# Initial loads of a diffusion-mixer layer: rotary tables issued after tiles 3 and 9, gate and second-head weights after tile pair six

## Chip, cores and metric

The kernel runs on one Trainium2 chip, as one program on 8 cores. Each core works on its own data and writes its own part of the output. The metric is the device time of the slowest core in microseconds. The median of three runs of the kernel before is 1244.4 us (1244.11 to 1258.07).

## What is computed

One layer of a hybrid backbone. Both branches read the same modulated input `h`:

```python
mod = silu(cond) @ w_mod + b_mod;  shift, scale, gate = split(mod, 3)
h = layernorm(x) * (1 + scale) + shift
proj = h @ w_in                                  # qa ka va za qr kr vr zr
oa = diff_attention(rope(qa), rope(ka) + context keys, va + context values, lam)
oa = (rmsnorm(oa) * subln_g * (1 - lam_init) * silu(za)) @ w_pa
orr = retention(qr, kr, vr, forward) + retention(..., backward)
orr = (layernorm(orr) * ret_gn_g * silu(zr)) @ w_pr
ga, gr = split(sigmoid(h @ w_gate + b_gate), 2)
out = (ga * oa + gr * orr) @ w_out
y = layernorm(alpha * x + gate * out) * ln_g + ln_b
```

A core holds 2560 tokens of width 1024: 512 context tokens, 1024 latent tokens of its own and 1024 of its partner's, which it needs for keys and values only. The rotary tables serve the 2048 latent tokens.

## The kernel before

Four stages follow one another on every engine: start, attention over 8 heads, retention over 8 heads, output. Within a stage each engine (PE, ACT, DVE, POOL) and the load queue of SP has its own list of instructions in program order; semaphores tie them together. The change touches only the start stage, in which the 2560 tokens are normalised, transposed and modulated, and head 0 is projected.

The start stage works on 20 tiles of 128 tokens (`g` = 0 to 19), in 10 pairs (`p` = 0 to 9). A tile goes this way: SP loads it into one of three buffers `XT` (L388); DVE takes its statistics (L553, L557); POOL works out 1/sqrt and the offset in four small steps (`root`, L430 to L436); ACT normalises it into `XN` (L476), which raises the semaphore `xn`; PE transposes it (L514); ACT (L485, six blocks of eight) and DVE (L583, two blocks) modulate a pair into `hTa` or `hTb`. SP may issue tile g once tile g-3 has been normalised (`wait_ge(s.xn, g - 2)`), so tile 8 is issued when tile 5 has been normalised, and so on. DVE, in pair p, modulates the pair, takes the statistics of tiles 2p+4 and 2p+5 and only then reads the projections ("units") of head 0.

The modulation itself comes from four blocks of `w_mod` (`wm`, issued first of all on POOL's queue), which PE multiplies at L524, 32 small products a block. No pair can be modulated before the fourth block is in: this is `mod_mm`, and after it `modT`. Until then tiles 0 to 3 are normalised and the tiles up to 6 are loaded.

Head 0 is projected in five bundles, after the pairs 2, 4, 6, 8 and 9 (`AFTER_PAIR`). The bundles behind pairs 4 and 6 need the first half of the rotary tables (columns 0 to 1023), those behind pairs 8 and 9 the second half. At the end of the stage PE multiplies the gate part of `w_mod` (L763, the buffers `wm[0]` and `wm[1]` loaded a second time), and DVE adds it to `gate_bc`. The weights of head 1, `WA[1]`, are first read by PE in the attention stage (L749 behind the first products).

There are three loading queues on the same 16 DMA engines. POOL's (software) carries everything that is cast to bf16: `wm`, `WA`, `ckT`, `cvb`. SP's (hardware) carries the tiles, the rotary tables and the 1 MB row block `gate_bc`. ACT's carries thirteen small constants at the start.

Of the kernel before, what the change touches and what calls it, by code (L numbers as in the profile page):

```python
# [380 lines left out]
def sp_start(nc, d, t, s):  # L381
    sp = nc.sync
    sp.dma_start(out=t.condT, in_=d.condT).then_inc(s.cond_ld, 16)
    sp.dma_start(out=t.ident, in_=d.ident).then_inc(s.id_ld, 16)
    for g in range(20):
        if g >= 3:
            sp.wait_ge(s.xn, g - 2)
        sp.dma_start(out=t.XT[g % 3], in_=d.xs[g * 128:(g + 1) * 128, :]).then_inc((s.x_ld0, s.x_ld1, s.x_ld2)[g % 3], 16)  # L388
        if g == 7:
            sp.dma_start(out=t.ropeC[:, 0:1024], in_=d.ropeC[:, 0:1024]).then_inc(s.rope_ld0, 16)  # L390
            sp.dma_start(out=t.ropeS[:, 0:1024], in_=d.ropeS[:, 0:1024]).then_inc(s.rope_ld0, 16)
        if g == 15:
            sp.dma_start(out=t.ropeC[:, 1024:2048], in_=d.ropeC[:, 1024:2048]).then_inc(s.rope_ld1, 16)
            sp.dma_start(out=t.ropeS[:, 1024:2048], in_=d.ropeS[:, 1024:2048]).then_inc(s.rope_ld1, 16)
    sp.dma_start(out=t.gate_bc, in_=d.bgrow).then_inc(s.row_ld, 16)
# [5 lines left out]
def load_wa(nc, d, t, s, h):  # L401
    v = d.wa[h].rearrange("(kt p) c -> p kt c", p=128)
    nc.gpsimd.dma_start(out=t.WA[h % 2], in_=v).then_inc((s.wa_ld0, s.wa_ld1)[h % 2], 16)


def pool_start(nc, d, t, s):
    pool = nc.gpsimd
    wv = d.wmod.rearrange("(kt p) c -> p kt c", p=128)
    wm_ld = (s.wm_ld0, s.wm_ld1, s.wm_ld2, s.wm_ld3)
    for blk in range(4):  # L410
        pool.dma_start(out=t.wm[blk], in_=wv[:, :, blk * 512:(blk + 1) * 512]).then_inc(wm_ld[blk], 16)
    load_wa(nc, d, t, s, 0)
    pool.memset(t.epsm, MOD_EPS).then_inc(s.memset, 1)
    pool.memset(t.eps2, LN_EPS).then_inc(s.memset, 1)
    pool.memset(t.mhalf2, -0.5).then_inc(s.memset, 1)
    pool.memset(t.zero1, 0.0).then_inc(s.memset, 1)
    pool.memset(t.lnb, math.log(0.125)).then_inc(s.memset, 1)
    pool.memset(t.kfar, 0.0).then_inc(s.memset, 1)
    pool.memset(t.CDf, 1.0).then_inc(s.memset, 1)
    pool.memset(t.cvb[:, :, :, 128:129], 1.0).then_inc(s.memset, 1)  # L420
    for i in range(2):
        pool.memset(t.vS[i][:, :, 128:129], 1.0).then_inc(s.memset, 1)
    pool.wait_ge(s.memset, MEMSETS)

    def root(g):
        u = g % 3
        pool.wait_ge(s.ln_stat, 3 * g + 3)
        if g >= 3:
            pool.wait_ge(s.xn, g - 2)
        pool.tensor_tensor(out=t.rsl[u], in0=t.mv[u][:, 1:2], in1=t.epsm, op=ALU.add).then_inc(s.ln_rs, 1)  # L430
        pool.wait_ge(s.ln_rs, 4 * g + 1)
        pool.tensor_tensor(out=t.rsl[u], in0=t.rsl[u], in1=t.mhalf2[:, 0:1], op=ALU.pow).then_inc(s.ln_rs, 1)
        pool.wait_ge(s.ln_rs, 4 * g + 2)
        pool.tensor_tensor(out=t.nbl[u], in0=t.mv[u][:, 0:1], in1=t.rsl[u], op=ALU.mult).then_inc(s.ln_rs, 1)
        pool.wait_ge(s.ln_rs, 4 * g + 3)
        pool.tensor_tensor(out=t.nbl[u], in0=t.zero1, in1=t.nbl[u], op=ALU.subtract).then_inc(s.ln_rs, 1)  # L436

    for g in range(4):
        root(g)
    pool.dma_start(out=t.ckT, in_=d.ckT.rearrange("h p j -> p h j")).then_inc(s.ck_ld, 16)  # L440
    for j in range(2):
        pool.dma_start(out=t.cvb[:, j, :, 0:128],
                       in_=d.cv[j * 128:(j + 1) * 128, :].rearrange("p (h v) -> p h v", h=8)).then_inc(s.cv_ld, 16)
    for p in range(10):
        for g in (2 * p + 4, 2 * p + 5):
            if g < 20:
                root(g)
        if p == 1:
            pool.wait_ge(s.mod_mm, 1)
            for hf in range(2):  # L450
                pool.dma_start(out=t.wm[hf], in_=wv[:, :, 2048 + hf * 512:2048 + (hf + 1) * 512]).then_inc(wm_ld[hf], 16)
            load_wa(nc, d, t, s, 1)
        if p in AFTER_PAIR:
            for kind, a in FIRST_UNITS[AFTER_PAIR[p]]:
                if kind in ("qr", "kr"):
                    rope(nc, t, s, 0, kind, a)
# [582 lines left out]
def rope(nc, t, s, h, kind, a):  # L1039

    pool = nc.gpsimd
    i = h % 2
    ri = rope_count(h, kind, a) - 1
    pool.wait_ge(s.rope_s, ri + 1)
    pool.tensor_tensor(out=t.rs[ri % 2], in0=t.rs[ri % 2], in1=t.ropeS[:, (a - 1) * 512:a * 512], op=ALU.mult).then_inc(s.rope_m, 1)  # L1045
    if h >= 2:
        pool.wait_ge(s.av, STEPS * (h - 1))
    pool.wait_ge(s.u_dve, U2[h, kind, a] + 1)
    pool.wait_ge(s.rope_m, ri + 1)
    dst = (t.qT if kind == "qr" else t.kT)[i][:, a * 512:(a + 1) * 512]  # L1050
    pool.tensor_tensor(out=dst, in0=t.r1[ri % 2], in1=t.rs[ri % 2], op=ALU.add).then_inc(s.rope_add, 1)
# [578 lines left out]
def build_program():  # L1630
    nc = bass.Bass("TRN2", target_bir_lowering=False)
    d = declare_io(nc)
    t = alloc_tiles(nc)
    s = alloc_sems(nc)
    for stage in (pe_start, pe_attn, pe_ret, pe_out):
        stage(nc, d, t, s)
    for stage in (act_start, act_attn, act_ret, act_out):
        stage(nc, d, t, s)
    for stage in (dve_start, dve_attn, dve_ret, dve_out):
        stage(nc, d, t, s)  # L1640
    for stage in (pool_start, pool_attn, pool_ret, pool_out):
        stage(nc, d, t, s)
    for stage in (sp_start, sp_attn, sp_ret, sp_out):
        stage(nc, d, t, s)
    return nc
# [136 lines left out]
```

## Time and profile before

| | |
|---|---|
| median of three runs | 1244.4 us (1244.11 to 1258.07) |
| profiled execution | 1243.67 us |
| its span, slowest cores 2 and 6 | 1242.6 us |
| its span, fastest core 1 | 1231.0 us |
| PE busy | 1021.4 us (82%) |
| ACT busy | 571.8 us (46%) |
| DVE busy | 550.1 us (44%) |
| POOL busy | 387.3 us (31%) |
| start stage ends, attention begins, on core 2 | about 160 us |

The profile is of core 2. A slice of the page's table is 31 us wide; the first five slices are the start stage. PE is busy there 1, 3, 5, 5 and 7 tenths of the time, against 8 or 9 in the attention stage, while the 16 DMA engines are busy 9 tenths in the first three slices and 5 and 2 in the next two. A transfer's "us to landing" is from its issue to the moment at which its semaphore is complete.

### The profile page before, as it was taken

The page shows a single profiled execution, that of the slowest core. Times are in us where ns is not written, and L with a number is a line of the kernel's source. Part 1 is how long each engine was busy: PE and PEld are TensorE (multiplying, and loading weights), DVE is VectorE, ACT ScalarE, POOL GpSimd, SP SyncE. Part 2 cuts the span into 40 slices and gives each one's busy share as a digit, 9 for nine tenths or more (in the row PEclk, how much of TensorE's full clock was granted, in tenths as well). Part 3 has the DMA queues.
Part 4 walks back from the last instruction along what each step waited for, and adds up shares of the span by engine and source line. Part 5 has one row for each costly group of instructions (what it writes and reads, how often), then busy time and mean ns, then how long its engine had stood idle before and what let it go on. Part 6 is the DMA issues. An engine that isn't in the chain of part 4 may idle for free.

```text
span 1242.6 us, 26327 instructions; the slowest of 8 cores (1231.0 to 1242.6 us)
## 1 busy us (share of the span) xinstructions
PE 1021.4 (82%) x9205; PEld 642.9 (52%) x9296; DVE 550.1 (44%) x1480; ACT 571.8 (46%) x838; POOL 387.3 (31%) x552
## 2 busy tenths in 40 slices
PE   1355788899999989999987799889988279999993
PEld 1333545556565646465654676666666134444441
DVE  2244464654536363645442234444455311213674
ACT  1344446575565656565657345445555311121221
POOL 3123341331505051423310102222211258423556
PEclk8577899999999999999989899999999679999997
DMA  9995220201102020200020022212200268656954
GB/s 186 174 204 149 84 36 18 36 18 18 28 11 35 19 35 19 36 19 2 18 39 15 2 31 32 31 27 31 31 6 6 52 160 178 95 79 99 160 156 146
DMA packets 58032, 78.24 MB, mean 63 GB/s; under 512 B 5552, under 2 KB 48304, under 8 KB 57648
## 3 DMA queue, kind: packets, MB, share of 16 engines
q0 software_dynamic: 42640, 38.80, 22.5%
q1 hardware_dynamic: 13392, 37.30, 9.2%
q8 instruction: 79, 1.29, 0.4%
q10 hardware_dynamic: 1872, 0.44, 0.2%
q14 instruction: 49, 0.40, 0.1%
HBM read 103.80 MB, written 11.53 MB: 93 GB/s over the span
## 4 chain that ended last, share of the span: by engine, by line
PE 63%; DVE 9%; issue 9%; DMA 8%; ACT 6%; POOL 4%; DVEq 0%; ACTq 0%; POOLq 0%; SPq 0%
PE PS L1484 13%; PE PS L808 10%; PE PS L749 9%; PE PS L1194 8%; PE PS L787 6%; PE PS L746 5%; DMA s_wm<-w_mod 4%; PE PS L1199 3%; DMA s_WG<-wg 3%; ACT s_E L858 2%; DMA s_XT<-xs 2%; PE PS L1469 2%; DVE s_oa L995 1%; POOL s_Z L1583 1%; PE PS L818 1%
## 5 line engine op out<-in xcount | busy, mean ns | idle before, releaser
L858 ACT ACTIVATE s_E<-PS 128x1024 bf16<-128x1024 f32 x304 | 308.0, 1023 | 187.8 <-PE PS L787 187.5
L808 PE MATMUL PS<-s_vS,s_E 128*128 128x129 bf16 x2176 | 170.1, 221 | 15.4 <-ACT s_E L858 10.5
L808 PEld LDWEIGHTS PS<-s_vS,s_E 128*128 128x128 bf16 x2176 | 141.6, 98 | 66.2 <-issue 32.6
L749 PE MATMUL PS<-s_hTa,s_WA 128*128 128x512 bf16 x528 | 148.2, 388 | 5.1 <-issue 2.8
L1072 POOL TENSOR_TENSOR s_ss<-s_ss,s_eps 128x2 f32<-128x2 f32 x48 | 9.6, 201 | 324.1 <-DVE s_o L999 324.1
L787 PE MATMUL PS<-s_qT,s_kT 64*128 64x256 bf16 x1088 | 107.7, 277 | 0.0
L1484 PE MATMUL PS<-s_hTa,s_WG 128*128 128x512 bf16 x377 | 90.2, 392 | 20.2 <-DMA s_WG<-wg 19.9
L1194 PE MATMUL PS<-s_WR,s_hTa 128*128 128x256 bf16 x768 | 93.8, 278 | 7.9 <-ACT s_qpl L1283 6.7
L1194 PEld LDWEIGHTS PS<-s_WR,s_hTa 128*128 128x128 bf16 x768 | 73.3, 99 | 21.0 <-issue 9.0
L749 PEld LDWEIGHTS PS<-s_hTa,s_WA 128*128 128x128 bf16 x576 | 45.9, 99 | 60.9 <-issue 33.8
L1045 POOL TENSOR_TENSOR s_rs<-s_rs,s_ropeS 128x512 f32<-128x512 f32 x48 | 60.8, 1268 | 52.2 <-DVE s_rs L966 52.2
L746 PE MATMUL PS<-s_WA,s_hTa 128*128 128x128 bf16 x768 | 57.8, 231 | 23.3 <-DVE s_r L967 12.3
L1484 PEld LDWEIGHTS PS<-s_hTa,s_WG 128*128 128x128 bf16 x384 | 38.4, 100 | 68.3 <-issue 26.0
L746 PEld LDWEIGHTS PS<-s_WA,s_hTa 128*128 128x128 bf16 x768 | 48.2, 104 | 35.8 <-issue 35.0
L1506 ACT ACTIVATE s_ta<-PS,s_bgTh 128x512 f32<-128x512 f32 x24 | 16.5, 687 | 106.6 <-PE PS L1484 106.6
L1545 DVE SCALAR_TENSOR_TENSOR s_ta<-s_ta,PS 128x512 f32<-128x512 f32 x24 | 16.5, 688 | 106.9 <-PE PS L1484 106.4
L1599 POOL TENSOR_TENSOR s_mT<-s_ta,s_tr 128x512 bf16<-128x512 f32 x24 | 30.3, 1261 | 89.5 <-DVE s_tr L1549 89.4
L1393 POOL COPY s_qk<-s_qk 128x256 bf16<-128x256 bf16 x24 | 9.5, 397 | 151.8 <-ACT s_qk L1273 151.8
L1332 DVE TENSOR_TENSOR s_kd<-PS,s_kdcol 128x256 bf16<-128x256 f32 x48 | 20.3, 422 | 80.7 <-PE PS L1194 80.7
L1199 PE MATMUL PS<-s_hTa,s_WR 128*128 128x512 bf16 x184 | 43.2, 378 | 14.1 <-ACT s_vr L1276 13.6
L514 PE MATMUL PS<-s_ident,s_XN 128*128 128x128 f32 x160 | 29.2, 347 | 30.6 <-ACT s_XN L476 20.0
L476 ACT ACTIVATE s_XN<-s_XT,s_nbl,s_rsl 128x1024 f32<-128x1024 f32 x20 | 24.8, 1242 | 61.6 <-POOL s_nbl L436 35.5
(181 smaller groups left out, 1814.4 us busy)
## 6 DMA issues: line engine op xcount, KB each, us to landing
s_WG<-wg POOLq DMA_DIRECT2D x16, 1024.0 KB, 10.5
s_XT<-xs SPq DMA_DIRECT2D x20, 512.0 KB, 8.2
s_WA<-wa POOLq DMA_DIRECT2D x8, 1024.0 KB, 10.1
s_wm<-w_mod POOLq DMA_DIRECT2D x6, 1024.0 KB, 27.0
s_WR<-wr POOLq DMA_DIRECT2D x8, 768.0 KB, 8.3
s_X<-xs SPq DMA_DIRECT2D x12, 512.0 KB, 8.0
y<-s_Z SPq DMA_DIRECT2D x12, 512.0 KB, 3.6
s_Z<-w_out SPq DMA_DIRECT2D x8, 512.0 KB, 10.3
```

What stands on the lines that cost most here:

```text
L514: ins = pe.transpose(t.PS[:, pair_bank(p) + kt // 2, c0:c0 + 128], t.XN[g % 3][:, kt * 128:(kt + 1) * 128], t.ident)
L746: ins = pe.matmul(PS[:, b, t4 * 128:(t4 + 1) * 128], lhsT=hcols(t, kt, tt * 128, 128), rhs=W[:, kt, c0:c0 + 128], start=(kt == 0), stop=(k ...
L749: ins = pe.matmul(PS[:, b, :], lhsT=W[:, x, c0:c0 + 128], rhs=hcols(t, x, a * 512, 512), start=(x == 0), stop=(x == 7))
L787: ins = pe.matmul(PS[:, (gs % 2) * 2 + m, j * 256:(j + 1) * 256], lhsT=kap[64 * m:64 * m + 64, :], rhs=t.qT[i][64 * m:64 * m + 64, q0:q0 + ...
L808: ins = pe.matmul(PS[:, 4 + qt, m * 256:m * 256 + 129], lhsT=E[:, m, j, qt * 128:(qt + 1) * 128], rhs=vap, start=(kp == 0 and j == 0 and m ...
L858: act.activation(out=t.E[gs % 3], in_=PS[:, b:b + 2, :].rearrange("p m (j q) -> p m j q", j=2), func=AF.Exp, scale=0.125).then_inc(s.ex, 1)
L1045: pool.tensor_tensor(out=t.rs[ri % 2], in0=t.rs[ri % 2], in1=t.ropeS[:, (a - 1) * 512:a * 512], op=ALU.mult).then_inc(s.rope_m, 1)
L1194: ins = pe.matmul(PS[:, b, t2 * 256:t2 * 256 + 256 - c0], lhsT=hcols(t, kt, tt * 128, 128), rhs=t.WR[i][:, kt, c0:256], start=(kt == 0), s ...
L1199: ins = pe.matmul(PS[:, b, :], lhsT=t.WR[i][:, kt, 256:384], rhs=hcols(t, kt, a * 512, 512), start=(kt == 0), stop=(kt == 7))
L1469: ins = pe.matmul(PS[:, 6 + hf, :], lhsT=t.mT[:, kt, tt * 128:(tt + 1) * 128], rhs=W[:, kt, hf * 512:(hf + 1) * 512], start=(kt == 0), sto ...
L1484: ins = pe.matmul(PS[:, u % NB4, :], lhsT=W[:, kt, q * 128:(q + 1) * 128], rhs=src[:, kt, tg * 512:(tg + 1) * 512], start=(kt == 0), stop= ...
L1599: pool.tensor_tensor(out=t.mT[:, j, tg * 512:(tg + 1) * 512], in0=t.ta[n % 2], in1=t.tr[n % 2], op=ALU.add).then_inc(s.g_m, 1)
```

## The change

The four rotary loads and the three loads behind the gate and head 1 keep their sizes, queues, destinations and semaphores. They are issued at other places. The first rotary pair (2 x 512 KB) is issued behind tile 3 in place of tile 7, the second behind tile 9 in place of tile 15. The gate part of `w_mod` (2 x 1024 KB as written, twice that as read) and `WA[1]` (1024 KB as written) are issued on POOL behind the roots of tiles 14 and 15 in place of those of tiles 6 and 7.

```diff
@@ sp_start
         sp.dma_start(out=t.XT[g % 3], in_=d.xs[g * 128:(g + 1) * 128, :]).then_inc((s.x_ld0, s.x_ld1, s.x_ld2)[g % 3], 16)
-        if g == 7:
+        if g == 3:
             sp.dma_start(out=t.ropeC[:, 0:1024], in_=d.ropeC[:, 0:1024]).then_inc(s.rope_ld0, 16)
             sp.dma_start(out=t.ropeS[:, 0:1024], in_=d.ropeS[:, 0:1024]).then_inc(s.rope_ld0, 16)
-        if g == 15:
+        if g == 9:
             sp.dma_start(out=t.ropeC[:, 1024:2048], in_=d.ropeC[:, 1024:2048]).then_inc(s.rope_ld1, 16)
             sp.dma_start(out=t.ropeS[:, 1024:2048], in_=d.ropeS[:, 1024:2048]).then_inc(s.rope_ld1, 16)
@@ pool_start
             if g < 20:
                 root(g)
-        if p == 1:
+        if p == 5:
             pool.wait_ge(s.mod_mm, 1)
             for hf in range(2):
                 pool.dma_start(out=t.wm[hf], in_=wv[:, :, 2048 + hf * 512:2048 + (hf + 1) * 512]).then_inc(wm_ld[hf], 16)
```

The list of SP, at the tiles 2 to 9: the loads of a tile are the lines with `XT` (the buffers 103, 104 and 105 in turn), and the first lines shown are tiles 2 and 3.

```order
 L388 DMA s_XT_105_147<-xs 128x1024
 L388 DMA s_XT_103_145<-xs 128x1024
-L388 DMA s_XT_104_146<-xs 128x1024
-L388 DMA s_XT_105_147<-xs 128x1024
-L388 DMA s_XT_103_145<-xs 128x1024
-L388 DMA s_XT_104_146<-xs 128x1024
 L390 DMA s_ropeC_107<-ropeC 128x1024
 L391 DMA s_ropeS_108<-ropeS 128x1024
-L388 DMA s_XT_105_147<-xs 128x1024
-L388 DMA s_XT_103_145<-xs 128x1024
```

The first rotary pair now stands behind tile 3 and ahead of tile 4; tiles 4 to 7, which stood ahead of it, now stand behind it, and tiles 8 and 9 have nothing but tiles ahead of them.

The list of POOL, where the three loads go: the rows around them are the roots of tiles 14 (its last two steps are not shown), 15 and 16.

```order
 L434 TENSOR_TENSOR s_nbl_55_97<-s_mv_49_91,s_rsl_52_94 128x1
 L436 TENSOR_TENSOR s_nbl_55_97<-s_zero_10_52,s_nbl_55_97 128x1
+L451 DMA s_wm_106_148<-w_mod 128x8x512
+L451 DMA s_wm_107_149<-w_mod 128x8x512
+L403 DMA s_WA_60_102<-wa 128x8x512
 L430 TENSOR_TENSOR s_rsl_53_95<-s_mv_50_92,s_epsm_81 128x1
 L432 TENSOR_TENSOR s_rsl_53_95<-s_rsl_53_95,s_mhalf_9_51 128x1
```

The two steps ahead of the loads end the root of tile 15, and the root of tile 16 now waits for POOL to issue all three.

## Rows read from the trace of the kernel before

**Rows 1.** Cores: span and mean granted TensorE clock of each.
```profile
core 1: 1231.0 us, clock 0.956
core 2: 1242.6 us, clock 0.939
```

**Rows 2.** Chain that ended last, core 2, start stage: start us, us, what.
```profile
4.38 43.92 DMA s_wm<-w_mod
...
57.72 13.57 DMA s_XT<-xs
...
90.15 7.86 DMA s_XT<-xs
...
116.73 3.87 DMA s_XT<-xs
```

**Rows 3.** Timeline, DVE, statistics: start us, us, engine line, operands, [idle before <-releaser].
```profile
63.09 1.29 DVE L553 BATCH_NORM_STATS2 s_st<-s_XT 128x6 f32<-128x512 f32 x2 [6.13 <-DMA s_XT<-xs]
...
71.38 1.29 DVE L553 BATCH_NORM_STATS2 s_st<-s_XT 128x6 f32<-128x512 f32 x2 [5.72 <-DMA s_XT<-xs]
...
72.96 1.26 DVE L553 BATCH_NORM_STATS2 s_st<-s_XT 128x6 f32<-128x512 f32 x2
...
98.10 1.29 DVE L553 BATCH_NORM_STATS2 s_st<-s_XT 128x6 f32<-128x512 f32 x2 [5.08 <-DMA s_XT<-xs]
...
120.70 1.29 DVE L553 BATCH_NORM_STATS2 s_st<-s_XT 128x6 f32<-128x512 f32 x2 [2.53 <-DMA s_XT<-xs]
```

**Rows 4.** Windows of 5 us: PE, PEld, DVE, ACT, POOL, PEclk, DMA share, GB/s.
```profile
45.00:50.00 5.00, 0.99 (x32) 0.93 (x32) 0.29 (x3) 0.12 (x1) 0.00 (x0) 0.50 1.01 130
...
95.00:100.00 5.00, 0.00 (x0) 0.00 (x0) 1.73 (x5) 1.16 (x1) 0.03 (x1) 0.65 0.95 283
```

**Rows 5.** Timeline, PE: the products with w_mod blocks 1, 2 and 3.
```profile
32.96 0.99 PE L524 MATMUL PS<-s_silT,s_wm 128*128 128x2 bf16 x32 [10.74 <-DMA s_wm<-w_mod]
41.30 0.99 PE L524 MATMUL PS<-s_silT,s_wm 128*128 128x2 bf16 x32 [7.34 <-DMA s_wm<-w_mod]
48.44 0.99 PE L524 MATMUL PS<-s_silT,s_wm 128*128 128x2 bf16 x32 [6.15 <-DMA s_wm<-w_mod]
```

**Rows 6.** DMA issues, us to landing: w_mod block 0, issued at 1.58.
```profile
s_wm<-w_mod POOLq DMA_DIRECT2D x1, 1024.0 KB, 18.4
```

**Rows 7.** Timeline, ACT: tile 6 normalised; its end lets SP issue tile 9.
```profile
60.24 1.25 ACT L476 ACTIVATE s_XN<-s_XT,s_nbl,s_rsl 128x1024 f32<-128x1024 f32 x1
```

**Rows 8.** DMA issues, us to landing: tile 8, tile 9.
```profile
s_XT<-xs SPq DMA_DIRECT2D x1, 512.0 KB, 13.6
...
s_XT<-xs SPq DMA_DIRECT2D x1, 512.0 KB, 11.3
```

**Rows 9.** DMA issues, us to landing: tiles 13, 17, 19; then gate block 0, WA[1].
```profile
s_XT<-xs SPq DMA_DIRECT2D x1, 512.0 KB, 7.9
...
s_XT<-xs SPq DMA_DIRECT2D x1, 512.0 KB, 3.9
...
s_XT<-xs SPq DMA_DIRECT2D x1, 512.0 KB, 5.3
...
s_wm<-w_mod POOLq DMA_DIRECT2D x1, 1024.0 KB, 16.9
...
s_WA<-wa POOLq DMA_DIRECT2D x1, 1024.0 KB, 33.4
```

**Rows 10.** Timeline, POOL: the three issues, and the root of tile 16.
```profile
66.83 1.82 POOL L451 DMA_DIRECT2D s_wm<-w_mod  x2 [0.32 <-issue]
...
68.62 0.90 POOL L403 DMA_DIRECT2D s_WA<-wa  x1
...
118.37 0.19 POOL L430 TENSOR_TENSOR s_rsl<-s_mv,s_epsm 128x1 f32<-128x1 f32 x1 [1.54 <-ACT s_XN L476]
```

**Rows 11.** Timeline, all engines: who needs tiles 18, 19, the gate block, head 1's weights.
```profile
133.44 1.27 DVE L553 BATCH_NORM_STATS2 s_st<-s_XT 128x6 f32<-128x512 f32 x2
...
135.02 1.26 DVE L553 BATCH_NORM_STATS2 s_st<-s_XT 128x6 f32<-128x512 f32 x2
...
152.87 7.07 PE L763 MATMUL PS<-s_wm,s_silB 128*128 128x512 bf16 x31
...
162.41 1.47 PE L749 MATMUL PS<-s_hTa,s_WA 128*128 128x512 bf16 x6
```

**Rows 12.** Timeline, PE: the same 32 products, cold and warm.
```profile
101.21 3.57 PE L746 MATMUL PS<-s_WA,s_hTa 128*128 128x128 bf16 x32 [8.18 <-DVE s_r L967]
...
139.12 1.95 PE L746 MATMUL PS<-s_WA,s_hTb 128*128 128x128 bf16 x32
```

## The prediction

> **What bounds the kernel now.** I read the cores first. Core 2 is among the slowest, 1242.6 us against 1231.0 us for core 1 [rows 1], and the page is of core 2. Then the chain that ended last, in the start stage alone, since nothing else is edited. Four of its pieces are transfers [rows 2]: 43.92 us in which all waits for the fourth block of `w_mod`, then three tiles of `xs`, of 13.57, 7.86 and 3.87 us. By the issue rule (tile g goes when tile g-3 is normalised) these are tiles 8, 13 and 17. The timeline of DVE shows the same from the side of the waiter: it idles 5.72 us for tile 8, 5.08 us for tile 13 and 2.53 us for tile 17 [rows 3]. The statistics of these tiles stand ahead of the reads of head 0's projections on DVE, so PE stands too.
>
> Next, why these tiles are late. A tile that nothing disturbs lands in 3.9 us (tile 17), the same 512 KB take 7.9 us as tile 13 [rows 9]. What differs is the company: the gate blocks, issued at 66.8, land after 16.9 us and more, and `WA[1]`, issued at 68.6, after 33.4 us, at 102.0 [rows 9, 10]. Tile 13 flies from 90.15 to 98.0, inside that. Tile 8 has another neighbour: the two rotary tables stand just ahead of it on its own queue. The windows show the 16 DMA engines full while this lasts: share 1.01 at 45 to 50 us and 0.95 at 95 to 100 us [rows 4].
>
> **The change part by part.** All of it moves transfers, nothing is added or removed. Four terms, in order of time.
>
> **A, the rotary megabyte ahead of the modulation: a loss.** SP now issues the first two tables right behind tile 3, at about 18 us, while the `w_mod` blocks 1 to 3 are still on their way. Block 0 lands at 1.58 + 18.4 = 20.0 us [rows 6]; PE's starts give blocks 1, 2 and 3 as 32.96, 41.30 and 48.44 us [rows 5]. So block 3, with no tile beside it, took 7.1 us; block 2, with tile 6 beside it, 8.3 us; block 1, with tiles 3, 4 and 5, 12.9 us. A piece of 512 KB in SP's queue thus delays the weights by 1.2 us (8.3 - 7.1) at the least and by 1.9 us ((12.9 - 7.1) / 3) at the most. Two tables: 2.4 to 3.8 us. I take 3.0, a little under the middle, because tile 3 had begun before block 0 was in, which the rate of 1.9 does not see fully but the other rate, with one tile in an otherwise idle queue, understates. The time falls on the path at full size: between 33 and 48 us PE, ACT, DVE and POOL only wait for `w_mod`. Tiles 4, 5 and 6 come later too, but are not needed until the modulation is there.
>
> The row shows weights and tiles stretching each other although they were issued by different engines (12.9 against 7.1 us). The Trainium skill ("DMA: Bandwidth & Descriptors", section "Queues, rings and completion order") says that each DMA engine takes turns between the queues that have work, packet by packet, which speaks against this edit, as the separate queue protects nothing; the trace agrees. The same page ("Anatomy of one DMA") prices moved data at bytes over 436 GB/s, an estimate of 2.4 us for the two tables, by which the total below would be 0.6 us lower.
>
> **B, tiles 8 and 9 without the rotary tables ahead: a gain that has to pay for A first.** Before, tile 7 is in at about 63.0 us (DVE begins at 63.09 [rows 3]), tile 8 at 57.72 + 13.6 = 71.3 and tile 9, issued when tile 6 is normalised at 60.24 + 1.25 = 61.5 [rows 7], at 61.5 + 11.3 = 72.8 [rows 8]. Between 63.0 and 72.8 us the queue brought four pieces of 512 KB (two tables, tiles 8 and 9), 2.45 us each. Now every issue here is 3.0 us later, since all of it hangs on the modulation: tile 7 lands at 66.0, tile 8 at 66.0 + 2.45 = 68.4, tile 9, issued at 64.5, at 70.9. DVE takes tile 9 at 70.9, where before it began at 72.96 [rows 3]. Gain 2.1 us, A included. Best case: A only 2.4 and tile 9 as fast as an undisturbed one, 63.9 + 3.9 = 67.8; then tile 8 decides (66.0 - 0.6 + 2.45 = 67.85, and 1.6 of DVE for tile 8, 69.45), gain 3.5 us. Worst case: A 3.8 and tile 9 in 7.9 us, 65.3 + 7.9 = 73.2: a loss of 0.2.
>
> The second rotary pair now follows tile 9. Tile 10 stands behind it, but is needed only after pair 3 is modulated, past 80 us, and issued near 71; even 7.9 us bring it in at 79.
>
> **C, tile 13 without the gate weights beside it: a gain.** It lands in 3.9 us in place of 7.9 [rows 9]; DVE idles 5.08 us for it [rows 3], so the work ahead of it on DVE leaves room for all of this. Gain 4.0 us. It could be less if the wait were not the neighbour's doing; no row points there.
>
> **D, tile 17 with the gate weights beside it: a loss.** POOL issues the three loads right behind the root of tile 15, and SP issues tile 17 when tile 14 is normalised, 116.73 us in times of before [rows 2], which is within a microsecond of the same moment. So the 3 MB that left tile 13 meet tile 17, which DVE already waits for. Bounds: 0 (3.9 us as now) and 4.0 us (7.9 us, as tile 13). A load of POOL needs its own issue (0.9 us each, [rows 10]) and time until its packets move, and tile 17 has a flight of only 3.9, so the two overlap for less than half of it. I take 1.5.
>
> **Costed at nothing.** POOL's 1.82 + 0.90 us of issuing [rows 10] now delay the root of tile 16: begun at 118.37 before, it can start at about 119.9. Behind it is the normalising of tile 16, and behind that the issue of tile 19, which landed 5.3 us after 122.1 [rows 9], at 127.4; with 1.5 us of delay and 7.9 us in flight it is 131.5, and DVE wants it at 135.02 [rows 11]. Tile 18, issued at 118.2, has until 133.44. The gate block 0 lands 16.9 us after 116.9, at 133.8, against 152.87; `WA[1]` lands 33.4 us after 118.6, at 152.0, against 162.41 [rows 9, 11]. That last cover of 10 us is the thinnest for weights; gone, each microsecond more would stop PE at the first product of head 1.
>
> Sum: A and B together -2.1, C -4.0, D +1.5: -4.6 us. Against the profiled execution's 1243.67 us this gives 1239.1. That execution lies 0.7 us under the median shown, so in terms of a median I say 1239.7.
>
> **The rivals.**
>
> *The wait goes over whole to tile 17.* D costs 4.0, as tile 13's row has it, and B brings between 2.1 and nothing. Total -2.1 to 0: 1242.3 to 1244.4 us. For it: the issue times coincide. Against: the loads need time to start.
>
> *Slower, by the company of tile 17.* If POOL's three loads are in full flow and the issue holds, tile 17 may take as long as the slowest fed tile, 13.6 us as tile 8 [rows 8]: D is then 9.7 and the total -2.1 - 4.0 + 9.7 = +3.6, 1248.0 us. It decides from the point at which tile 17 takes 3.9 + 6.1 = 10.0 us. Against: tile 8 had two tables ahead of it in its own queue; tile 17 has none.
>
> *More than the waits: the clock.* PE's 32 products take 3.57 us after 8.18 us of idling and 1.95 us when warm [rows 12], and the granted clock at 95 to 100 us is 0.65 [rows 4], on its way from the upper level, 2.4 GHz, to the lower of 1.2 GHz. If the halved idle time keeps the clock up, 1.6 us come on top here and as much at the next bundle, and with D near 0 the total is -6.1 - 3.2 = -9.3: 1235.1 us. For it: the wait is halved. Against: 4 us of idling stay.
>
> *The start's gain does not reach the end.* The later stages would have to be held by something fixed. They only follow the start through semaphores, so I see none; 1244 us.
>
> **How the numbers follow.** Forecast (1237.5 to 1241.8) 0.45; wait passed on to tile 17 0.22; clock gain 0.15; slower 0.11; gain lost on the way 0.07. The range runs from the clock case with some scatter below it, 1234, to short of the slower case, 1247, and leaves out under 2 in 10. A difference of under 2% (25 us) is about what a measurement of this kernel cannot tell from no change, and every case lies inside that: 0.01 faster, 0.98 within, 0.01 slower.
>
> **What would show it.** A: PE's product with block 3 starts near 51.4 in place of 48.44 us. B: DVE's wait for tile 8 shrinks, tile 9's statistics begin near 71. C: tile 13 lands in about 4 us, and the idle time before its statistics is about 1 us. D: tile 17 in 5 to 6 us. The gate products begin near 148. It is wrong if A is far over 4 us, if tile 17 takes 10 us, or if PE waits for `WA` at its first product of head 1.

## The result, and the profile after

The changed kernel takes 1237.43 us (median of four runs, 1235.38 to 1239.07) against 1244.26 us before: a ratio of 0.9943, 95% interval 0.9925 to 0.9961. That is 6.8 us by the medians, where 4.6 were forecast, and since a difference of under 2% counts as none here, the verdict is "same", although the interval lies clear of 1. A second comparison on another chip gave 0.9955 (0.9941 to 0.9968), 5.6 us. In some executions of either kernel the cores of one die show a lower granted clock and take some per cent longer; the ratios leave these out.

Cores of the changed kernel, span and mean granted clock:

```profile
core 0: 1222.8 us, clock 0.944
core 1: 1237.1 us, clock 0.939
...
die 0 (median of its cores): 1233.7 us, clock 0.941
```

The slowest core is now core 1, which was the fastest before [rows 1]. Such a reshuffle warns against comparing the two slowest cores with each other. So the steps below are read on all eight cores, and a mean is taken. The stretch from the start of attention to the end of the span is the same before and after, 1078.7 and 1078.6 us as mean over the cores (span less the start of L787), but it ranges from 1072.9 to 1084.1 us over the cores of the changed kernel and from 1073.1 to 1083.1 us over those of the kernel before. That spread is as wide without the change as with it, and twice as wide as the gain; as mean over the cores the whole gain is made ahead of attention. All this is one profiled execution of each kernel.

The chain that ended last, core 1, start stage, answers to [rows 2]:

```profile
4.38 48.77 DMA s_wm<-w_mod
...
66.43 5.41 DMA s_XT<-xs
...
88.82 5.08 DMA s_XT<-xs
...
112.44 4.94 DMA s_XT<-xs
```

Against [rows 2], which is of core 2, the wait for `w_mod` has grown by 4.85 us, and the three pieces for tiles are now 5.41, 5.08 and 4.94 us. Their sum of 15.4 us stands against 25.3. The first of them is no longer tile 8 but tile 9: 66.43 is the end of the normalising of tile 6.

The statistics on DVE, core 1, changed kernel, answer to [rows 3]:

```profile
66.49 1.29 DVE L553 BATCH_NORM_STATS2 s_st<-s_XT 128x6 f32<-128x512 f32 x2 [4.67 <-DMA s_XT<-xs]
...
71.93 1.29 DVE L553 BATCH_NORM_STATS2 s_st<-s_XT 128x6 f32<-128x512 f32 x2 [1.30 <-DMA s_XT<-xs]
...
94.00 1.29 DVE L553 BATCH_NORM_STATS2 s_st<-s_XT 128x6 f32<-128x512 f32 x2 [3.31 <-DMA s_XT<-xs]
...
117.47 1.29 DVE L553 BATCH_NORM_STATS2 s_st<-s_XT 128x6 f32<-128x512 f32 x2 [3.41 <-DMA s_XT<-xs]
```

The same core before the change, at tiles 8, 13 and 17:

```profile
69.68 1.28 DVE L553 BATCH_NORM_STATS2 s_st<-s_XT 128x6 f32<-128x512 f32 x2 [3.99 <-DMA s_XT<-xs]
...
97.21 1.28 DVE L553 BATCH_NORM_STATS2 s_st<-s_XT 128x6 f32<-128x512 f32 x2 [6.69 <-DMA s_XT<-xs]
...
118.75 1.28 DVE L553 BATCH_NORM_STATS2 s_st<-s_XT 128x6 f32<-128x512 f32 x2 [1.55 <-DMA s_XT<-xs]
```

The wait for tile 8 is gone (a short one for tile 9 is left), that for tile 13 is halved. Tile 17's has grown from 1.55 to 3.41 us.

PE's products with `w_mod` blocks 1 to 3, core 1, answer to [rows 5]:

```profile
39.30 0.99 PE L524 MATMUL PS<-s_silT,s_wm 128*128 128x2 bf16 x32 [18.07 <-DMA s_wm<-w_mod]
46.75 0.99 PE L524 MATMUL PS<-s_silT,s_wm 128*128 128x2 bf16 x32 [6.46 <-DMA s_wm<-w_mod]
53.29 0.99 PE L524 MATMUL PS<-s_silT,s_wm 128*128 128x2 bf16 x32 [5.54 <-DMA s_wm<-w_mod]
```

The same core before the change, blocks 1 and 3:

```profile
32.90 0.99 PE L524 MATMUL PS<-s_silT,s_wm 128*128 128x2 bf16 x32 [11.33 <-DMA s_wm<-w_mod]
...
48.32 0.99 PE L524 MATMUL PS<-s_silT,s_wm 128*128 128x2 bf16 x32 [6.50 <-DMA s_wm<-w_mod]
```

The whole loss arises at block 1, which the tables fly beside: 6.4 us on this core. Blocks 2 and 3 win 1.4 us of it back, so that block 3 is 5.0 us late. As mean over the cores block 1 is 4.0 us late and block 3 3.4.

Where the time goes, as mean over the eight cores (start of each piece of work in us, read from the timeline of each core):

| point | before | changed | gain so far |
|---|---|---|---|
| w_mod block 3 multiplied | 48.6 | 52.0 | -3.4 |
| statistics of tile 9 | 71.8 | 71.2 | 0.6 |
| statistics of tile 10 | 84.2 | 83.1 | 1.1 |
| statistics of tile 13 | 97.3 | 91.8 | 5.5 |
| statistics of tile 14 | 111.0 | 104.7 | 6.2 |
| statistics of tile 17 | 119.6 | 114.0 | 5.6 |
| first scores of attention | 158.7 | 153.3 | 5.4 |

### The profile page after: what moved, and what is told of

Its sections match the earlier page's. It is cut to its first block, busy times and chain, and to the rows that moved or that the text cites. A ratio compares the mean times of both kernels' runs of the same rounds, so it can differ in the third digit from the quotient of the medians.

```text
span 1237.1 us, 26418 instructions; the slowest of 8 cores (1222.8 to 1237.1 us)
## 1 busy us (share of the span) xinstructions
PE 1033.1 (84%) x9296; PEld 642.7 (52%) x9296; DVE 548.9 (44%) x1480; ACT 572.2 (46%) x838; POOL 386.4 (31%) x552
## 4 chain that ended last, share of the span: by engine, by line
PE 64%; DVE 9%; issue 8%; DMA 8%; ACT 6%; POOL 4%; DVEq 0%; ACTq 0%; POOLq 0%; SPq 0%
PE PS L1484 13%; PE PS L808 10%; PE PS L749 10%; PE PS L1194 8%; PE PS L787 6%; PE PS L746 5%; DMA s_wm<-w_mod 4%; PE PS L1199 4%; DMA s_WG<-wg 3%; ACT s_E L858 2%; PE PS L1469 2%; DVE s_oa L995 1%; DMA s_XT<-xs 1%; POOL s_Z L1583 1%; PE PS L818 1%
## 5 line engine op out<-in xcount | busy, mean ns | idle before, releaser
L858 ACT ACTIVATE s_E<-PS 128x1024 bf16<-128x1024 f32 x304 | 308.3, 1024 | 186.5 <-PE PS L787 186.0
L749 PE MATMUL PS<-s_hTa,s_WA 128*128 128x512 bf16 x576 | 163.8, 397 | 1.0 <-ACT s_hTa L485 1.0
L787 PE MATMUL PS<-s_qT,s_kT 64*128 64x256 bf16 x1088 | 107.3, 276 | 0.0
L1194 PEld LDWEIGHTS PS<-s_WR,s_hTa 128*128 128x128 bf16 x768 | 73.3, 99 | 20.6 <-issue 9.0
L1045 POOL TENSOR_TENSOR s_rs<-s_rs,s_ropeS 128x512 f32<-128x512 f32 x48 | 60.8, 1267 | 51.3 <-DVE s_rs L966 51.0
L746 PEld LDWEIGHTS PS<-s_WA,s_hTa 128*128 128x128 bf16 x768 | 47.7, 103 | 25.2 <-issue 24.4
L1273 ACT ACTIVATE s_qk<-PS 128x256 bf16<-128x256 f32 x48 | 18.2, 380 | 71.5 <-PE PS L1210 49.7
```

Of the source, the lines that this page charges most:

```text
L746: ins = pe.matmul(PS[:, b, t4 * 128:(t4 + 1) * 128], lhsT=hcols(t, kt, tt * 128, 128), rhs=W[:, kt, c0:c0 + 128], start=(kt == 0), stop=(k ...
L749: ins = pe.matmul(PS[:, b, :], lhsT=W[:, x, c0:c0 + 128], rhs=hcols(t, x, a * 512, 512), start=(x == 0), stop=(x == 7))
L787: ins = pe.matmul(PS[:, (gs % 2) * 2 + m, j * 256:(j + 1) * 256], lhsT=kap[64 * m:64 * m + 64, :], rhs=t.qT[i][64 * m:64 * m + 64, q0:q0 + ...
L858: act.activation(out=t.E[gs % 3], in_=PS[:, b:b + 2, :].rearrange("p m (j q) -> p m j q", j=2), func=AF.Exp, scale=0.125).then_inc(s.ex, 1)
L1194: ins = pe.matmul(PS[:, b, t2 * 256:t2 * 256 + 256 - c0], lhsT=hcols(t, kt, tt * 128, 128), rhs=t.WR[i][:, kt, c0:256], start=(kt == 0), s ...
```

## The experiments

Each kernel differs from the changed one by the lines shown. Single edits of this size are close to the scatter of the total, so every run is also read by the same points of the start stage. Ratios are against the kernel before on the same chip. The first two rows are the first comparison. The next four kernels ran on one chip (here called the second), the next three on a third, the last three on a fourth. The kernel before was profiled in the first comparison only, so the points of the other chips have no such row beside them: compare points within a chip, or the distance between two points of a kernel, and take the gain against the kernel before from the ratio. Across chips the points differ by a microsecond for no reason of the order: block 3 comes at 48.6 us in the kernel before and at 47.5 with the gate weights only, though the two are the same up to there.

| kernel | ratio (95% interval) | block 3 | tile 9 | tile 13 | tile 17 | attention |
|---|---|---|---|---|---|---|
| before (first comparison) | | 48.6 | 71.8 | 97.3 | 119.6 | 158.7 |
| changed (first comparison) | 0.9943 (0.9925 to 0.9961) | 52.0 | 71.2 | 91.8 | 114.0 | 153.3 |
| tables only | 0.9996 (0.9985 to 1.0006) | 51.3 | 70.0 | 94.8 | 116.4 | 155.4 |
| gate weights only | 0.9966 (0.9955 to 0.9977) | 47.5 | 69.9 | 90.6 | 112.1 | 151.1 |
| tables behind 9 and 12 | 0.9931 (0.9913 to 0.9948) | 47.2 | 66.3 | 87.0 | 108.7 | 147.9 |
| both pairs behind 3 | 0.9975 (0.9959 to 0.9991) | 54.7 | 72.8 | 92.4 | 114.0 | 153.0 |
| changed again | 0.9955 (0.9941 to 0.9968) | 50.9 | 69.6 | 89.9 | 111.7 | 151.1 |
| context loads late | 0.9938 (0.9924 to 0.9952) | 47.5 | 65.0 | 88.1 | 110.4 | 149.7 |
| gate weights behind pair 6 | 0.9938 (0.9922 to 0.9954) | 47.7 | 66.5 | 86.9 | 108.4 | 147.6 |
| changed, filled | 0.9907 (0.9857 to 0.9958) | 50.5 | 69.4 | 89.2 | 109.2 | 150.2 |
| 9 and 12, filled | 0.9885 (0.9830 to 0.9939) | 47.8 | 66.5 | 86.4 | 107.6 | 147.9 |
| 9 and 12 again | 0.9893 (0.9830 to 0.9956) | 48.1 | 66.7 | 87.8 | 109.7 | 148.8 |

### Tables only

```diff
-        if p == 5:
+        if p == 1:
```

> Rotary tables as in the changed kernel (behind tiles 3 and 9), gate block and WA[1] back behind pair 1. My theory, each transfer costs what it stands beside: block 3 of w_mod is multiplied at about 52.0 us as mean over the cores (48.6 before), tile 9's statistics at about 71 us (71.8 before), tile 13 still flies beside the gate weights for 7 to 8 us, total 0 to -1.5 us against before, about 1243.5. Rival, the earlier tables carry the gain: 1240 or less, and tile 13 on time without the gate weights moved.

Block 3 comes at 51.3 us, tile 9 at 70.0, and tile 13 still waits. Total 0.9996, a difference of 0.5 us whose interval holds zero. The early tables alone buy nothing that can be measured, as the expectation of 0 to 1.5 us allowed: what they take from `w_mod` they give back at tiles 8 and 9. Tile 13 on core 2 shows that its wait does not depend on them:

```profile
96.95 1.29 DVE L553 BATCH_NORM_STATS2 s_st<-s_XT 128x6 f32<-128x512 f32 x2 [6.01 <-DMA s_XT<-xs]
```

### Gate weights only

```diff
-        if g == 3:
+        if g == 7:
-        if g == 9:
+        if g == 15:
```

> Gate block and WA[1] behind pair 5 as in the changed kernel, rotary tables back behind tiles 7 and 15. My theory: block 3 of w_mod at 48.6 us as before, tile 9's statistics at 71 to 72 us since the tables are ahead of it again, tile 13 lands in 4 to 5 us, total -4.5 to -5.5 us, about 1239. Rival, the gain needs both edits: -2 or less. Second rival, the rotary edit cost time on balance: then this kernel is faster than the changed one, under 1236.5.

Block 3 is back at 47.5 us. From tile 9 to tile 13 the cores now need 20.8 us, as in the changed kernel (20.6), against 25.5 before and 24.8 with the tables only. The same tile 13, core 2, with its gate neighbours gone:

```profile
89.77 1.29 DVE L553 BATCH_NORM_STATS2 s_st<-s_XT 128x6 f32<-128x512 f32 x2 [1.86 <-DMA s_XT<-xs]
```

Ratio 0.9966, 4.2 us, a little under the range that I expected (4.5 to 5.5). This edit carries the gain. With the first run the pieces multiply to 0.9962. The whole is 0.9943 (to 0.9961) in the first comparison and 0.9955 (to 0.9968) in the second: a little help between them is neither shown nor ruled out by the totals.

### The tables behind tiles 9 and 12

```diff
-        if g == 3:
+        if g == 9:
-        if g == 9:
+        if g == 12:
```

> Gate block and WA[1] behind pair 5; the rotary tables behind tile 9 and behind tile 12, so that no table flies ahead of the modulation and none is ahead of tiles 8 and 9. My theory: block 3 of w_mod at 48.6 us, tile 9's statistics at 66 to 67 us (71.8 before), tile 13's at 87 to 88, total -9 to -10 us against before, about 1234.5. Rival, tiles 7 to 9 are held by POOL's own transfers (WA[0], ckT, cvb) and not by the tables: tile 9 at 70 us or later, total -6 at most.

As expected on the path: block 3 at 47.2 and tile 9 at 66.3 us, which is 3.6 us ahead of the kernel with the gate weights only, where the tables still stand ahead of tile 8. Core 2, DVE, tiles 7 and 9:

```profile
60.85 1.29 DVE L553 BATCH_NORM_STATS2 s_st<-s_XT 128x6 f32<-128x512 f32 x2 [5.61 <-DMA s_XT<-xs]
...
65.23 1.29 DVE L553 BATCH_NORM_STATS2 s_st<-s_XT 128x6 f32<-128x512 f32 x2 [0.24 <-DMA s_XT<-xs]
```

Ratio 0.9931, 8.6 us, a little under the 9 to 10 expected. It is better than the kernel with the gate weights only (0.9966, the intervals are apart). Against the changed kernel (0.9943 and 0.9955) the intervals overlap; there the points decide, with attention starting at 147.6 to 148.8 us in three profiled executions of this layout (one of them with the gate weights a pair later), against 151.1 and 153.3 in the two of the changed kernel. Behind tile 9 the rotary megabyte costs nothing that shows: no core waits for tiles 10 to 12, and from tile 9 to tile 13 the cores need 20.7 us, against 20.6 in the changed kernel.

### Twice the dose ahead of the modulation

```diff
-        if g == 9:
+        if g == 3:
```

> The dose doubled: both rotary pairs (2 MB) behind tile 3, gate block and WA[1] behind pair 5. My theory: block 3 of w_mod is delayed by twice the 3.4 us of the changed kernel, to about 55.4 us, and all behind it follows, total 3 us worse than the changed kernel, about 1240.5. Rival, the later block 3 in the changed kernel is not due to the tables: block 3 at 52 and the time of the changed kernel, 1237.4.

Block 3 comes at 54.7 us, 7.3 us later than with no table ahead of it (47.3, the mean of the two runs before this one), after 4.0 us for one pair in the run with the tables only. On core 2:

```profile
36.38 0.99 PE L524 MATMUL PS<-s_silT,s_wm 128*128 128x2 bf16 x32 [15.40 <-DMA s_wm<-w_mod]
47.28 0.99 PE L524 MATMUL PS<-s_silT,s_wm 128*128 128x2 bf16 x32 [9.91 <-DMA s_wm<-w_mod]
53.87 0.99 PE L524 MATMUL PS<-s_silT,s_wm 128*128 128x2 bf16 x32 [5.59 <-DMA s_wm<-w_mod]
```

So the delay grows with the bytes, 3.7 to 4.0 us for each megabyte, and it is the tables that cause it. Ratio 0.9975, where 0.997 was expected.

### The changed kernel again

No edit.

> The changed kernel itself, on this chip, as the control for the single edits. My theory, the two edits add up: the tables alone brought a ratio of 0.9996 and the gate weights alone 0.9966, so this one gives about 0.996, -4.7 us. Rival, the edits help each other (tile 17 or the clock) and the first comparison's 0.9943 holds: -7 us, with attention starting at least 2 us earlier as mean over the cores than with the gate weights alone.

Ratio 0.9955, which holds the sum of the single edits in its interval; attention starts at 151.1 us, like the kernel with the gate weights only on the second chip, where the rival, that the two edits help each other, asked for 2 us less. The points are against the rival; the interval of the ratio holds both 0.9962 and 0.9943.

### The context loads later

```diff
-        if g == 3:
+        if g == 9:
-        if g == 9:
+        if g == 12:
-    pool.dma_start(out=t.ckT, in_=d.ckT.rearrange("h p j -> p h j")).then_inc(s.ck_ld, 16)
-    for j in range(2):
-        pool.dma_start(out=t.cvb[:, j, :, 0:128],
-                       in_=d.cv[j * 128:(j + 1) * 128, :].rearrange("p (h v) -> p h v", h=8)).then_inc(s.cv_ld, 16)
     for p in range(10):
...
+        if p == 2:
+            pool.dma_start(out=t.ckT, in_=d.ckT.rearrange("h p j -> p h j")).then_inc(s.ck_ld, 16)
+            for j in range(2):
+                pool.dma_start(out=t.cvb[:, j, :, 0:128],
+                               in_=d.cv[j * 128:(j + 1) * 128, :].rearrange("p (h v) -> p h v", h=8)).then_inc(s.cv_ld, 16)
```

> The layout with the tables behind tiles 9 and 12 and the gate weights behind pair 5, and in addition the context loads ckT and cvb issued behind pair 2 in place of the root of tile 3. Tile 7 still waits about 6.2 us in all layouts. My theory: it is the company of WA[0], ckT and cvb on POOL's queue. Without the last two tile 7's statistics begin near 58.5 us (61.9 with them), tile 9's near 63.5 to 64 (66.3), total 2 to 3 us under the same layout without it, about 1231. Rival, the late block 3 of w_mod is followed by WA[0] alone and this holds tile 7: tile 7 at 61 or later, no gain.

Most of the cause of tile 7's wait is found, the gain is not. Tile 7 starts at 58.6 us in place of 61.9, as expected, and its wait falls from 6.2 to 2.5 us as mean over the cores; tile 9 starts at 65.0, a microsecond later than expected. On core 2 the waits for tiles 7, 9, 12 and 13 read so:

```profile
58.38 1.29 DVE L554 BATCH_NORM_STATS2 s_st<-s_XT 128x6 f32<-128x512 f32 x2 [2.11 <-DMA s_XT<-xs]
...
64.05 1.29 DVE L554 BATCH_NORM_STATS2 s_st<-s_XT 128x6 f32<-128x512 f32 x2 [1.46 <-DMA s_XT<-xs]
...
79.93 1.29 DVE L554 BATCH_NORM_STATS2 s_st<-s_XT 128x6 f32<-128x512 f32 x2 [1.39 <-DMA s_XT<-xs]
...
88.46 1.29 DVE L554 BATCH_NORM_STATS2 s_st<-s_XT 128x6 f32<-128x512 f32 x2 [6.87 <-DMA s_XT<-xs]
```

The wait before tile 13 of [rows 3] is back, 6.87 us here and 4.5 as mean over the cores, against 2.1 in the same layout without this edit. The context loads are all that stands at another place: on core 2 they are issued from 67.7 us on and the last of them lands at about 92, so they now fly beside tiles 10 to 13. Attention starts at 149.7 us, against 147.9 without the edit, and the ratio of 0.9938 is no better. The expectation of 1231 us was wrong: I had priced the place that the loads leave and not the one to which they go.

### Gate weights behind pair 6

```diff
-        if g == 3:
+        if g == 9:
-        if g == 9:
+        if g == 12:
-        if p == 5:
+        if p == 6:
```

> The same layout (tables behind tiles 9 and 12), with the gate weights and WA[1] behind pair 6, after the root of tile 17, so that tile 17 flies alone. My theory of term D, small: tile 17's wait falls from 2.3 us to 1.6 on all cores, under 1 us of gain at its statistics. The cover of the weights goes: gate block 1 needs some 24 us from about 110 and WA[1] 33 us, near 143 to 145, against 141 and about 150: the gate products wait 0 to 3 us, WA[1] does not. Total within 2 us of the layout without this edit. Rival, tile 17 carries a large price: 3 us or more faster.

From tile 14 to tile 17 the cores need 8.5 us, against 8.9 with the gate weights behind pair 5. Term D by itself is thus worth 0.4 us as mean, or 0.3 against the 8.8 us of the other execution of that layout; the wait for tile 17 falls from 2.3 to 1.9, where 1.6 was expected. Neither the gate products nor head 1's first products wait for their weights, and the total is the same within the intervals (0.9938 and 0.9931). The cover that I called the thinnest still holds after one more step.

### Throwaway products in PE's waits

```diff
             for kind, a in FIRST_UNITS[AFTER_PAIR[p]]:
                 pe.wait_ge(s.hT_a, len(ACT_BLOCKS) * 2 * (a + 1))
                 pe.wait_ge(s.hT_d, len(DVE_BLOCKS) * 2 * (a + 1))
+                if kind == "v" and a < 3:
+                    for _ in range(10):
+                        pe.matmul(t.PS[:, 5, :], lhsT=t.WA[0][:, 0, 0:128], rhs=hcols(t, 0, a * 512, 512), start=True, stop=True)
```

Once on the changed kernel, once on the kernel with the tables behind tiles 9 and 12, which also ran once more without it.

> The changed kernel with ten throwaway products of 128x512 on PE ahead of the third unit of the first three bundles (v 0, v 1, v 2), into a PSUM bank that nothing reads. They lie in the wait of PE for DVE. It measures the clock's part of the start stage by itself: my theory, the following 32 products of 128x128 take 1.95 us in place of 3.3 to 3.6 as the granted clock stays at the upper level, and the eight of 128x512 behind them 1.9 in place of 2.5 to 3. That is 1.5 to 2.5 us for each of three bundles where the products lie in the wait, 3 to 6 us in all against the changed kernel, about 1231. Rival, the cold products are not on the path (DVE or a tile ends the wait behind them): no gain, or a loss of up to 2 us where the filler outlasts the wait.

> The layout with the rotary tables behind tiles 9 and 12, gate weights behind pair 5, with the same throwaway products. My theory: the same 3 to 6 us on top of that layout, about 1228. Rival: as 1233, no gain.

> The layout with the rotary tables behind tiles 9 and 12, without the throwaway products, once more as the control on this chip: ratio 0.993 against before, attention starting at 147.5 to 148.5 us as mean over the cores. Rival, the 0.9931 was chance: 0.9955 like the changed kernel.

On this chip the kernel before varied from 1238.5 to 1256.6 us in the runs that the ratios use, so the totals settle nothing; the lowest run of each is 1238.5 before, 1232.0 for the layout without filler, 1234.1 with it and 1233.7 for the changed kernel with it. The gain of 3 to 6 us that I expected is in none of them. The control without filler has 0.9893 (0.9830 to 0.9956), which holds the 0.993 expected and its rival of 0.9955 too, and starts attention at 148.8 us. The start stage does tell something. PE on core 3, the 32 products behind the wait in the second bundle, changed kernel without the filler (the run on the third chip):

```profile
93.11 3.27 PE L746 MATMUL PS<-s_WA,s_hTa 128*128 128x128 bf16 x32 [3.85 <-DVE s_r L967]
```

and with it:

```profile
90.06 1.95 PE L749 MATMUL PS<-s_WA,s_hTa 128*128 128x128 bf16 x32 [1.98 <-DVE s_r L970]
```

As mean over the cores these 32 products take 2.0 us in place of 3.2, and tile 13 to tile 14 take 11.3 us in place of 12.8. With the tables behind 9 and 12, where both kernels ran on one chip, it is 11.9 in place of 13.1. The clock's price in the start stage is real, 1.2 to 1.5 us for this bundle. It did not reach the total. In the windows of core 5, the layout with the tables behind 9 and 12 on the fourth chip, without the filler and then with it (the column before the last two is the granted clock):

```profile
160.00:200.00 40.00, 34.16 (x323) 19.25 (x322) 23.33 (x71) 22.05 (x29) 15.74 (x15) 0.91 0.04 15
```

```profile
160.00:200.00 40.00, 37.86 (x343) 21.47 (x340) 20.51 (x63) 22.92 (x33) 11.93 (x12) 0.79 0.04 15
```

With the filler the granted clock of 160 to 200 us is 0.79 in place of 0.91 on this core, and 0.79 to 0.81 on all of the cores 2 to 7, where the control has 0.91 to 1.00. On the same six cores the gate products take 8.5 us up to the first scores, against 7.0. The control's cores 0 and 1 ran long (1248.6 and 1242.1 us), so I compare these six: the gate products begin at 140.3 us with the filler and 141.9 without, attention at 148.8 and 148.9, and from there to the end they need 1084.4 us against 1079.5. So the theory held for the price of the cold products and failed for the total: what the bundles won was gone by the first scores, and more was lost behind. The lower clock goes with the filler in both kernels that have it (all eight cores of the changed kernel with it need 8.5 us for the gate products). The 32 products of the fourth bundle show what it costs: 1.95 us on every core of the changed kernel, 2.27 to 2.28 on every core with the filler. Why the clock is lower is not settled by these runs.

## Why the prediction was right, and where it was off

The total of 1239.7 us stands against 1237.4 measured, inside the stated range, and the four terms had the signs that were told. Their sizes were off in both directions, and that the sum still came so near is partly luck. The steps one by one, as means over the cores:

**A, the rotary megabyte ahead of the modulation.** Predicted 3.0, bounds 2.4 to 3.8. Measured 3.4 in the first comparison, 4.0 and (twice the dose) 7.3 on the second chip, and 3.3 on the third (50.9 against 47.6, the mean of the two kernels beside it without tables). Over the cores of the first comparison it is anything from 0.6 to 5.0, and on core 2, from whose rows it was worked out, 4.6, which is over the bound. The sign and the place were right and the size a little low. The upper rate, from block 1 with three tiles beside it, was the better row, since the tables too fly beside block 1. The estimate from the Trainium skill ("DMA: Bandwidth & Descriptors", "Anatomy of one DMA"), 2.4 us for the two tables, is too low here: what the weights lose is more than the tables' bytes at 436 GB/s. Its rule on turns between the queues ("Queues, rings and completion order") agrees with the dose, 4.0 and 7.3 us for one and two megabytes on the other queue; the turns themselves no run here shows.

**B, tiles 8 and 9.** Predicted a gain of 2.1 us net of A; measured 0.6, and 1.5 on core 2. This net gain is what was mis-sized most in proportion. The working took the wait for tile 8 from core 2 alone, 5.72 us, where the mean over the cores is 4.0 and core 3 has 1.9: the rows of the slowest core were taken for all. The mechanism was right. On core 2 the gap from tile 7 to tile 9 fell from 9.9 to 4.9 us, as worked out; as mean it fell from 8.2 to 4.5, since there was less to win. Tile 8 is waited for on no core.

**C, tile 13.** Predicted 4.0; tile 10 to tile 13 needs 8.7 us in place of 13.1, a gain of 4.4 (waits for tiles 12 and 13 together 6.3 and 2.0 us). The kernel with the gate weights only shows the same without the other edit. The flight did not fall to 3.9 us everywhere (on core 1 it is 5.1), and the wait that is left is 2.0 us where about 1 was expected.

**D, tile 17.** Predicted a loss of 1.5, bounds 0 and 4.0. Tile 14 to tile 17 needs 9.3 us in place of 8.6, a loss of 0.7. The mean hides two groups. Cores 0, 3, 4 and 7 wait 1.6 to 1.9 us, less than the mean of 2.2 before, and cores 1, 2, 5 and 6 wait 3.4 to 4.2. The second group is in each pair (0 and 1, 2 and 3, and so on) the core that runs behind. POOL's issue on cores 0 and 1:

```profile
107.89 1.85 POOL L451 DMA_DIRECT2D s_wm<-w_mod  x2 [0.32 <-issue]
```

```profile
112.86 1.85 POOL L451 DMA_DIRECT2D s_wm<-w_mod  x2 [0.32 <-issue]
```

Tile 17 of core 1 leaves at 112.44 us, 0.4 us before its own gate weights but 4.6 us after its neighbour's. Its own weights follow at the same distance on both cores, so they are not what tells the two apart. The windows of the second microsecond after tile 17 may leave, on core 0 and on core 1 (the column before the last is the DMA share):

```profile
108.40:109.40 1.00, 1.00 (x6) 0.42 (x5) 0.66 (x2) 1.00 (x3) 1.00 (x2) 1.00 0.94 233
```

```profile
113.40:114.40 1.00, 1.00 (x6) 0.45 (x5) 0.49 (x2) 1.00 (x3) 1.00 (x2) 1.00 0.00 0
```

On core 0 the tile is being moved; on core 1 not a byte moves until 114.4. The nine profiled executions with the gate weights behind pair 5 hold 36 pairs of cores. In the 21 pairs in which one core lags by 1.8 to 5.0 us, the lagging core needs 4.9 to 5.9 us from the normalising of tile 14 to the statistics of tile 17, and the leading one 3.3 to 3.7; in the 15 pairs with a smaller lag the second core needs 3.5 to 4.7. The lag alone does not do it: where the gate weights stand elsewhere (the kernel before, the tables only, the gate weights behind pair 6), lags of 2.1 to 4.4 us come with 3.5 to 4.6. So tile 17 pays for its neighbour's weights, and on the lagging core only, 1.4 to 1.9 us in this execution. No kernel moved the weights of one core alone, and how the neighbour's loads hold the tile up stays open. The prediction looked only at the issue times within one core.

**The clock.** It was a rival with 0.15, priced at 3.2 us. Something of this kind came: tile 9 to 10 and tile 13 to 14, which hold no wait for a tile, are 0.5 and 0.7 us shorter. That it is the clock is likely and not shown core by core. On core 4 the first bundle shows the case as the rival told it, against 3.57 us before on that core, after 7.93 us of idling:

```profile
73.31 1.95 PE L746 MATMUL PS<-s_WA,s_hTa 128*128 128x128 bf16 x32 [3.26 <-DVE s_qT L942]
```

So B gave 1.5 us less than forecast (A's excess included), and C 0.4, D 0.8 and the clock 1.2 more. These errors nearly cancel, to 5.4 us at the start of attention against 4.6. The rest of the 6.8 us between the medians is within the scatter of the slowest core, and the second comparison has 5.6.

**What was costed at nothing** was free: POOL's issue ahead of the root of tile 16, tiles 18 and 19, the gate block and `WA[1]`. The gate block landed after 19.0 us and `WA[1]` after 32.6 on core 1, at 131.9 and 147.3 us, against needs at 150.5 and 160.1:

```profile
s_wm<-w_mod POOLq DMA_DIRECT2D x1, 1024.0 KB, 19.0
...
s_WA<-wa POOLq DMA_DIRECT2D x1, 1024.0 KB, 32.6
```

The rival that the gain does not reach the end falls with the equal stretches behind the start of attention, 1078.7 and 1078.6 us.

## What to carry to other kernels

A load that is moved takes its company with it: price the transfers that it leaves and those that it joins, and look for a place in which the tiles beside it have slack, as the tables had behind tile 9 (8.6 us gained, against 5.6 to 6.8 with them ahead of the modulation; the intervals overlap, but on the third chip attention starts 3.5 us earlier, with the gate weights a pair later as well). A megabyte that is not needed yet cost 3.3 to 4.0 us here when it was issued ahead of the transfer that everything waits for, though it went by another queue. Read a wait on all cores before a term rests on it, since the slowest core's is its own, and look at what the neighbouring core has in flight.

## What the runs showed that I had not expected

- The delay of the weights per megabyte of tables on the other queue was 3.3 to 4.0 us, at and over the upper end of the bounds that the rows of before gave (2.4 to 3.8).
- In each pair of neighbouring cores the one that lags waits for tile 17 twice as long (3.4 to 4.2 us) as the one ahead (1.6 to 1.9), and in all executions with this order of the loads it does so whenever it lags by more than 1.8 us.
- Ten throwaway products in three waits raised the granted clock in the start stage and were followed by a lower one in attention, 0.79 in place of 0.91 at 160 to 200 us on core 5. The gate products began 1.6 us earlier, and attention only 0.1.
